# Pending small steps and every other unit placed in the middle of a projection tile

## What was changed

A weight tile of eight chunks that is the next thing in a weave is now split into two parts of four chunks, each with its high and low products, into the same bank. Between the parts stands a callback of `weave`: it advances the units of the second of two sides and then flushes `later`. Units that start are shared out over the two sides. The first side advances before the tile, as all units did before. Where the filler's step is not such a tile, the callback runs right behind it. The flush that stood behind the tile in `run_on` is left out where the middle has done it.

```diff
-        in_hand = []
+        in_hand, middle = [], []
 
         def weight_tile(src, k, c0, n):
             if in_hand:
                 return in_hand.pop(0)
             b, o, free = psum.take()
+            if middle and k == KC:
+                i, wh, wl, there = slab(k * P)
+                half = KC // 2
+                for cols, first in ((range(half), True), (range(half, KC), False)):
+                    mark = add("mm", o=o[:, 0:n], wh=wh, wl=wl, cols=cols, there=there, free=flat(free) if first else [],
+                               first=first, last=not first, chunks=[src.at(j, c0, n) for j in cols], done=sig("slab")).done
+                    if first:
+                        middle.pop()()
+                slab_done(i, mark)
+                src.free = [mark]
+                return b, o, mark
...
         def weave(units, filler, active=3, rate=1.0):
 
-            waiting, running = list(units), []
+
+            waiting, sides = list(units), ([], [])
             filling, credit = True, 0.0
-            while waiting or running:
+
+            def advance(side):
+                side[:] = [u for u in side if next(u, None) is not None]
+
+            while waiting or sides[0] or sides[1]:
                 credit += rate
-                while waiting and credit >= 1 and len(running) < active:
-                    running.append(waiting.pop(0))
+                while waiting and credit >= 1 and len(sides[0]) + len(sides[1]) < active:
+                    sides[len(sides[0]) > len(sides[1])].append(waiting.pop(0))
                     credit -= 1
                 credit = min(credit, 1.0)
-                running = [u for u in running if next(u, None) is not None]
+                advance(sides[0])
+                middle.append(lambda: (advance(sides[1]), flush()))
                 if filling and next(filler, None) is None:
                     filling = False
-                    flush()
+                if middle:
+                    middle.pop()()
             while filling and next(filler, None) is not None:
                 pass
             flush()
...
+            done = bool(middle)
             ends = [t(src) for t in tiles[:ahead]]
-            flush()
+            if not done or middle:
+                flush()
             for end in ends:
                 end()
                 settle()
             yield True
             for t in tiles[ahead:]:
+                done = bool(middle)
                 end = t(src)
-                flush()
+                if not done or middle:
+                    flush()
                 end()
                 settle()
                 yield True
```

## The computation

```python
def first_block(...):
    for l in range(DEPTH):                       # DEPTH = 2
        hn = rms_norm(h, attn_norm_g[l])
        h = h + hybrid_mixer(hn, ...)            # three kinds of attention, gates, output projection
        h = h + memory_cross_attention(rms_norm(h, xattn_norm_g[l]), rms_norm(mem, mem_norm_g[l]), ...)
    return rms_norm(h, final_norm_g)

def second_block(...):
    for layer in range(DEPTH):
        h = h + 0.5 * swiglu(rms_norm_2(h, ffn1_norm[layer]), ...)
        hn = rms_norm_2(h, mix_norm[layer])
        y = even_mixer(hn, ...) if layer % 2 == 0 else odd_mixer(hn, ...)
        h = h + y
        h = h + 0.5 * swiglu(rms_norm_2(h, ffn2_norm[layer]), ...)
```

## Baseline

| | us |
|---|---|
| median of three runs | 1626.9 (1623.44 to 1628.52) |
| profiled execution, its own time | 1630.13 |
| profiled execution, span | 1628.3 |
| TensorE busy in the span | 1530.5 (94%) |
| VectorE busy | 1007.8 (62%) |
| ScalarE busy | 817.5 (50%) |
| GpSimd busy | 314.6 (19%) |
| mean granted TensorE clock | 0.97 |

### Its profile

The page is one execution under the profiler, slowest core; times in us unless marked ns, Lnnn a source line. Parts: engine busy times, 40 slices in busy tenths (PEclk is TensorE's granted clock), DMA queues, the critical chain, the costliest instruction groups (busy, mean ns, idle before and its releaser), DMA issues.

```text
span 1628.3 us, 29151 instructions
## 1 busy us (share of the span) xinstructions
PE 1530.5 (94%) x11701; PEld 1465.5 (90%) x11701; DVE 1007.8 (62%) x1758; ACT 817.5 (50%) x1464; POOL 314.6 (19%) x315
## 2 busy tenths in 40 slices
PE   6888997989987999999999899999999998999999
PEld 6778987878977999998888899999999997799999
DVE  7767655776757665548555365655565555676653
ACT  5646544556546444434555454444544445464442
POOL 4533101433101221001212112210122100122200
PEclk9989998999998999989999899999999999999999
DMA  6423543333534555554333265555555554265664
GB/s 226 126 85 98 194 140 110 114 117 98 175 117 135 177 178 175 166 174 125 105 127 103 85 201 171 178 172 168 181 178 171 169 182 135 75 189 186 187 186 133
DMA packets 72790, 244.73 MB, mean 150 GB/s; under 512 B 9040, under 2 KB 12368, under 8 KB 72656
## 3 DMA queue, kind: packets, MB, share of 16 engines
q1 hardware_dynamic: 72656, 242.87, 47.2%
HBM read 241.79 MB, written 1.05 MB: 149 GB/s over the span
## 4 chain that ended last, share of the span: by engine, by line
PE 76%; DVE 9%; ACT 7%; POOL 4%; issue 3%; DMA 1%; DVEq 0%; SPq 0%; ACTq 0%; POOLq 0%
PE bank L1522 23%; PE bank L1523 22%; PE bank L1527 22%; DVE w_lo L1823 3%; ACT w_hi L1665 2%; PE bank L1570 1%; ACT prob L1733 1%; PE bank L1541 1%; PE bank L1581 1%; PE bank L1537 1%; PE bank L1536 1%; DVE prob L1814 1%; PE bank L1653 1%; PE bank L1575 1%; PE bank L1550 1%
## 5 line engine op out<-in xcount | busy, mean ns | idle before, releaser
L1823 DVE TENSOR_TENSOR w_lo<-w_raw,w_hi 128x1024 fp32r<-128x1024 f32 (+1 forms) x464 | 588.5, 1277 | 60.8 <-ACT w_hi L1665 59.9
L1522 PE MATMUL bank<-xa_hi,w_hi 128*128 128x272 f32 (+1 forms) x2136 | 560.9, 295 | 18.5 <-ACT w_hi L1665 9.2
L1665 ACT ACTIVATE w_hi<-w_raw 128x1024 fp32r<-128x1024 f32 (+1 forms) x464 | 469.9, 1018 | 166.2 <-PE bank L1527 138.1
L1523 PE MATMUL bank<-xa_lo,w_hi 128*128 128x272 f32 (+1 forms) x2136 | 550.7, 290 | 0.0
L1522 PEld LDWEIGHTS bank<-xa_hi,w_hi 128*128 128x128 f32 x2136 | 411.6, 193 | 29.6 <-issue 15.1
L1523 PEld LDWEIGHTS bank<-xa_lo,w_hi 128*128 128x128 f32 x2136 | 412.5, 193 | 0.7
L1527 PE MATMUL bank<-xa_hi,w_lo 128*128 128x272 f32 (+1 forms) x2136 | 312.5, 287 | 1.1 <-DVE w_lo L1823 1.1
L1527 PEld LDWEIGHTS bank<-xa_hi,w_lo 128*128 128x128 f32 x2136 | 284.0, 190 | 1.3 <-DVE w_lo L1823 1.3
L2046 POOL TENSOR_TENSOR ffn_lo<-whole,ffn_hi 128x272 fp32r<-128x272 f32 (+1 forms) x84 | 102.6, 1221 | 397.9 <-ACT ffn_hi L1665 397.9
L1523 PE MATMUL bank<-ffn_lo,w_hi 128*128 128x272 f32 (+1 forms) x704 | 177.9, 286 | 0.0
L1522 PE MATMUL bank<-ffn_hi,w_hi 128*128 128x272 f32 (+1 forms) x704 | 177.8, 286 | 0.0
(11 more groups left out here) (318 smaller groups left out, 1853.9 us busy)
## 6 DMA issues: line engine op xcount, KB each, us to landing
w_raw<-in_ffn_in SPq DMA_DIRECT2D x176, 512.0 KB, 3.7
w_raw<-in_ffn_out SPq DMA_DIRECT2D x64, 512.0 KB, 3.6
w_raw<-in_w_in SPq DMA_DIRECT2D x48, 512.0 KB, 3.6
w_raw<-in_ev_in SPq DMA_DIRECT2D x41, 512.0 KB, 3.6
w_raw<-in_ffn_out SPq DMA_DIRECT2D x32, 384.0 KB, 4.1
w_raw<-in_w_out SPq DMA_DIRECT2D x16, 512.0 KB, 4.2
w_raw<-in_od_in SPq DMA_DIRECT2D x10, 512.0 KB, 4.4
w_raw<-in_w_xk SPq DMA_DIRECT2D x8, 512.0 KB, 3.6
```

Source lines behind the costliest of these rows:

```text
L1522: eng.matmul(st.o, st.wh[:, c], a_hi, start=st.first and j == 0, stop=False)
L1523: eng.matmul(st.o, st.wh[:, c], a_lo, start=False, stop=False)
L1665: return eng.activation(o, i, ACT.Copy)
L1823: eng.tensor_tensor(st.dst, st.src, st.hi.bitcast(F32), ALU.subtract).then_inc(S["lo"], 1)
```

## A guess before measuring

The prediction took in-order TensorE as the bound where the change acts; 8 + 2 - 3 = 7 us, plus perhaps 2 us of clock, gave 1626.9 - 9 = 1618 us, 8 times in 10 between 1604 and 1630.

## Timing with the edit

New time over old: 1.0097, so slower.

The changed kernel is slower: 1640.14 us, median of five runs (1637.22 to 1649.11), where the kernel before took 1628.06 us, median of the five runs of the same comparison (1623.44 to 1628.52). The ratio is 1.0097, with a 95% interval of 1.0068 to 1.0127. I had forecast 1618 us, with a range of 1604 to 1630 us.

The account below looks back on a forecast made before the run.

Parts of the forecast that it names:

- shorter waits: Woven stages: scores wait about 8 of 15 us less for rotated keys and normed queries, given 1.5 us more room per wait.
- better spread work of VectorE: Units advancing mid-tile spread VectorE's work; 2 us back of the 6.4 us that transposes waited for weighed probabilities.
- new waits: Rotations and head norms issued mid-tile stand only half a tile behind what they need; 3 us charged.
- 2 us of clock: TensorE's granted clock perhaps recovers with fewer gaps, giving 2 us more.
- My strongest way to end slower: VectorE over half a tile behind mid-tile; about 40 rotations and head norms stall TensorE some 0.5 us each, lower clock: 1636 us.

## Review

### Why the prediction was wrong

**The cause of the loss.** I had forecast 1618 us, from three terms in us (8 of shorter waits, 2 of better spread work of VectorE, less 3 of new waits) and 2 us of clock; the kernel took 1640.1 us against 1628.1 us. Moving attention units into the middle of the tile is what costs, and in the first block: with the units alone in the middle the kernel took 1644.5 us (ratio to before 1.012), with the pending steps alone 1626.5 us (1.0001), with the split and nothing between the parts 1625.1 us (0.9996), and with the whole change in the second block only 1625.2 us (0.9994). The largest part that one unit makes is that of the third block-attention unit (`moba_unit(2)`). It falls to the second side in both first-block mixers. Its steps come half a tile later, so it still holds two of the five probability buffers when the last pair of differential heads starts, and the second head of that pair is set back: its scores start 4.6 us after the first head's in the changed kernel, and 6.1 us with that unit alone in the middle. What VectorE and ScalarE do for that head comes late as well, and TensorE, near the end of the second mixer, stands 3.3 to 3.8 us for transposed probabilities instead of 1.7 us. With the pending steps and that unit alone in the middle the kernel took 1634.5 us (1.0067, where the pending steps alone have 1.0001). With a sixth buffer and the unit in the same place it took 1627.3 us (1.0011, interval 0.9998 to 1.0024), so nearly all of that unit's loss goes through the buffer. That run also has one buffer fewer for squares, and what a sixth buffer gives the kernel before was not tried. In the changed kernel, with that unit and the differential ones put back in front, the ratio falls from 1.0097 to 1.0047.

**The step that failed: "The half of the units that advances in the middle also spreads the work that VectorE gets".** I took this for a gain of 2 us, and it is the half that cost 1.2% when it stood alone. For the waits that I had in mind it was even better than forecast: transposes waited 1.0 us for weighed probabilities, where it had been 6.4 us. But I read a list of waits of one schedule as if each could be shortened alone. A unit's step does not only wait. It also covers the wait of the step behind it, and it frees buffers on which another unit's start depends. The scores of the differential heads waited 2.9 us for rotated keys before and 9.0 us after. In the second mixer transposes of the third block-attention unit stood just in front of them before, and stand behind the first head's scores now. With these units back in front the wait was 3.2 us. Turned probabilities went from 3.4 to 6.8 us.

**Waits for rotated keys and normed queries, forecast to fall by 8 us.** They did fall where I looked (15.2 us to 4.7 + 4.5 = 9.2 us, by 6 us), and this term is nearly right in size; the 6.1 us more for the differential keys took it back. Idle time of TensorE in total rose by 5.0 us, from 97.8 to 102.8 us, where I had 7 us less. And with the pending steps alone in the middle, where I had forecast 8 - 3 = 5 us of gain, the times show none: 1626.5 us, a ratio of 0.9985 to 1.0018. The mean granted clock was 0.969 there against 0.973 before. Span times clock, an estimate of the span at full clock, was 5.6 us less (1574.6 against 1580.2 us), so the gain may have been there and been lost to the clock.

**New waits of the pending steps, forecast at 3 us.** They came, and they were larger. The waits for the evicted query, for the squares from ScalarE and for the raw tiles of the even mixer add up to 16.1 us with the pending steps alone in the middle and to 10.6 us with the split alone, 5.5 us more; in the changed kernel they are 20.9 us, where they were 7.4 us before. The longest of them, in front of the first rotation, is no proof, though: it was 7.2 us in the changed kernel and 2.9 us before, but 6.2 us with the split alone, which leaves the pending steps where they were and costs nothing. With the pending steps alone TensorE reached the first sums of the stick-breaking heads at 54.2 us (50.9 us before, 52.0 us with the split alone), and the even mixer gained 5.7 us. My strongest way to end slower was that rotations and head norms stall TensorE, at 1636 us. That is near the measured time, for a cause that the runs do not show: that half of the change is neutral. Its sum did not come out either: 40 stalls of 0.5 us are 20 us, which makes 1638 us from my 1618 or 1647 us from 1626.9.

**The clock, forecast to give 2 us back.** It went the other way, and it is about half of the loss. In the profiled executions idle time rose by 5.0 us, while TensorE was busy 4.8 us longer with the same 11701 products. With the units alone in the middle it was busy 13.3 us longer, with 3.8 us more of idle time; over all runs, by span times clock, 4.4 of the 17 us would be there at full clock (0.965 against 0.973). The runs with the third unit alone in the middle, with five and with six buffers, show it as well: span times clock is 1577.5 us in both, though the spans differ by 8 us (clock 0.9655 and 0.9703). In the stretch around the wait of 3.3 us, where TensorE was busy for 7.5 of 11.5 us, the granted clock was 0.72, which is some of it at the lower level of 1.2 GHz and the rest at 2.4; in the same stage with the wait at 1.75 us, busy for 8.3 of 10 us, it was 1.00. The Trainium skill ("TensorE: Matmul & The Clock Gate", Part 1) says that the throttled state is the default and that activity releases it. These two stretches agree with that.

I had counted on the clock to follow the number of gaps. What decides it is not shown. The traces lean towards single long waits: gaps of over 2 us between products, counted in one trace each, are 14 with 41 us in all before, 20 with 65 us in the changed kernel and 19 with 61 us with the units alone, at clocks of 0.970, 0.967 and 0.963. But they lean no further than that. With the third unit and the differential ones in front such gaps came to 54 us, and the clock was 0.972. Around a wait of 2.19 us it was 0.86 with six buffers, around one of 2.21 us in the changed kernel 1.00, with TensorE busy for 9.8 of 12 us in both. And in the kernel before, the stretch with the wait of 1.70 us had 0.81.

**What stays open.** The changed kernel without the third unit and the differential ones in the middle is still 0.47% slower than before (1632.6 us). The traces place some of it, with one trace each: the even mixer took 191.7 to 193.1 us in the four kernels that have both its units shared out and its pending steps in the middle, 188.1 or 188.2 us in the four that have the pending steps alone there, and 190.6 us with the units alone (193.8 us before), so the two halves of the change take back each other's gain there. The second cross attention took 37.9 or 39.1 us with its heads shared out, and 35.6 or 35.7 us in most kernels without (37.2 us in one). Its scores waited at most 1.7 us for a head's query before, and 3.2 us after; whether sharing out the heads does that was not tried by itself. The 6 us of the differential pairs set apart by half a tile were not taken further, nor was the whole change run with six buffers.

### What to carry to other kernels

When engines take their work from one list, don't sum the waits that a new order would shorten: ask of each step that moves what it covered, and which ring of buffers it frees for whom. Check whether two units that used to start together still can; here one more buffer made up for nearly all that the later place of one unit had cost. And judge an order by TensorE's busy time and granted clock as well as by its idle time: two orders with the same products can differ in both.

### What the runs showed that I had not expected

- Two orders with the same products and nearly the same idle time (100.3 and 98.1 us in the profiled executions) differed by 8 us, for the most part through the granted clock (1633.9 and 1625.8 us mean span at 0.9655 and 0.9703, both 1577.5 us when multiplied by the clock). The kernel with the pending steps alone in the middle had the least of this product, 1574.6 us against 1580.2 us before, and yet the same time, at a clock of 0.969 against 0.973.
- Computing a weight tile in two parts, with the low weights needed after 8 products in place of 16, costs nothing that can be measured: 1625.05 us against 1627.16 us for the kernel before on the same chip.
